# Per-head variance on sixteen rows in the last three chunks of a recurrence's output norm

**Profiler page.** How to read it: one execution, slowest core, us unless ns; L and a number is a source line. 1 busy time by engine, 2 the same in 40 slices (tenths; PEclk the granted TensorE clock), 3 DMA queues, 4 the chain that set the end, 5 groups by cost and what they waited for, 6 DMA issues and landing times.

```text
span 1688.9 us, 35702 instructions
## 1 busy us (share of the span) xinstructions
PE 1557.9 (92%) x14631; PEld 1467.7 (87%) x14631; DVE 1112.2 (66%) x1671; ACT 832.0 (49%) x1432; POOL 332.6 (20%) x353
## 2 busy tenths in 40 slices
PE   7787899999999968997987999999999987899998
PEld 7774799999999967876766999999999965599998
DVE  6964476766766467886567766556665579577663
ACT  5555554455444337843444544444444434665442
POOL 0602221112111133343211111111111023121100
PEclk9985899999999979999997999999999988899999
DMA  7540155554555533330002555555555521065553
GB/s 240 176 141 1 47 179 189 186 188 150 188 175 175 184 107 122 126 125 3 4 4 88 167 175 173 185 160 178 176 174 184 188 76 63 2 195 179 188 186 125
DMA packets 67698, 235.34 MB, mean 139 GB/s; under 512 B 8272, under 2 KB 11472, under 8 KB 67536
## 3 DMA queue, kind: packets, MB, share of 16 engines
q1 hardware_dynamic: 66096, 231.31, 42.3%
q10 hardware_dynamic: 1440, 1.76, 0.4%
HBM read 230.94 MB, written 1.05 MB: 137 GB/s over the span
## 4 chain that ended last, share of the span: by engine, by line
PE 79%; DVE 11%; issue 5%; ACT 3%; POOL 1%; DMA 1%; DVEq 0%; POOLq 0%; ACTq 0%; SPq 0%
PE ps L498 77%; DVE w_lo L1878 2%; PE ps L506 1%; DVE cacc L2004 1%; DVE xraw L2261 1%; PE ps L888 1%; DVE rs L2417 1%; ACT sR L1435 1%; POOL sq L2795 0%; DVE ZZ L2385 0%; DVE sR L2693 0%; DVE sR L2677 0%; DVE sR L2115 0%; ACT w_hi L1275 0%; DVE sR L2109 0%
## 5 line engine op out<-in xcount | busy, mean ns | idle before, releaser
L1878 DVE TENSOR_TENSOR w_lo<-w_raw,w_hi 128x1024 fp32r<-128x1024 f32 x434 | 602.8, 1393 | 76.2 <-ACT w_hi L1275 76.2
L1275 ACT ACTIVATE w_hi<-w_raw 128x1024 fp32r<-128x1024 f32 x434 | 455.8, 1051 | 199.6 <-PE ps L498 188.7
L498 PE MATMUL ps<-x_hi,w_hi 128*128 128x272 f32 (+1 forms) x1800 | 523.0, 291 | 11.9 <-DVE w_lo L1878 11.8
L498 PE MATMUL ps<-x_hi,w_lo 128*128 128x272 f32 (+1 forms) x1800 | 519.3, 289 | 0.0
L498 PE MATMUL ps<-x_lo,w_hi 128*128 128x272 f32 (+1 forms) x1800 | 518.2, 288 | 0.0
L498 PEld LDWEIGHTS ps<-x_hi,w_hi 128*128 128x128 f32 x1800 | 344.5, 191 | 16.8 <-DVE w_lo L1878 12.4
L498 PEld LDWEIGHTS ps<-x_lo,w_hi 128*128 128x128 f32 x1800 | 344.0, 191 | 0.4
L498 PEld LDWEIGHTS ps<-x_hi,w_lo 128*128 128x128 f32 x1800 | 344.3, 191 | 0.0
L498 PE MATMUL ps<-f_prod_hi,w_lo 128*128 128x272 f32 (+1 forms) x880 | 251.0, 285 | 0.0
L498 PE MATMUL ps<-f_prod_hi,w_hi 128*128 128x272 f32 (+1 forms) x880 | 250.7, 285 | 0.0
L498 PE MATMUL ps<-f_prod_lo,w_hi 128*128 128x272 f32 (+1 forms) x880 | 250.2, 284 | 0.0
(11 more groups left out here) (394 smaller groups left out, 2298.6 us busy)
## 6 DMA issues: line engine op xcount, KB each, us to landing
w_raw<-w_dram SPq DMA_DIRECT2D x434, 512.0 KB, 3.5
h<-x_dram SPq DMA_DIRECT2D x4, 256.0 KB, 5.5
out_dram<-h SPq DMA_DIRECT2D x1, 1024.0 KB, 4.7
cs<-consts_dram SPq DMA_DIRECT2D x1, 704.0 KB, 7.6
cs<-consts_dram ACTq DMA_DIRECT2D x1, 552.5 KB, 3.4
cs<-consts_dram SPq DMA_DIRECT2D x1, 436.0 KB, 9.7
cs<-consts_dram SPq DMA_DIRECT2D x1, 400.0 KB, 3.2
Xc<-kcT ACTq DMA_DIRECT2D x2, 128.0 KB, 5.4
```

The lines of the kernel that those rows point to most:

```text
L498: return pe.matmul(o, lhsT, rhs, start=start, stop=stop)
L1275: act.activation(hi_at(n), raw_at(n), ACT.Copy).then_inc(s_hi, 1)
L1878: dve.tensor_tensor(lo_at(n), raw_at(n), hi_at(n).bitcast(F32), ALU.subtract).then_inc(s_lo, 1)
```

**Timings so far.**

| | us |
|---|---|
| median of three runs | 1688.48 |
| the profiled execution's own time | 1690.89 |
| its span in the profile | 1688.9 |
| PE busy | 1557.9 (92%) |
| DVE busy | 1112.2 (66%) |
| ACT busy | 832.0 (49%) |
| share of PE in the chain that ended last | 79% |
| share of DVE in it | 11% |

**Computes.**

```python
y = wkv7_scan(rh, decay.reshape(B, T, H, N), kh, vh, -kk, kk * ah)
yf = y.astype(jnp.float32)
mu = jnp.mean(yf, axis=-1, keepdims=True)            # over the 64 channels of a head
var = jnp.mean((yf - mu) ** 2, axis=-1, keepdims=True)
yn = ((yf - mu) * lax.rsqrt(var + RWKV_LN_EPS)).astype(h.dtype).reshape(B, T, D) * lnx_g + lnx_b
bonus = (jnp.sum(rh * kh * r_k, axis=-1, keepdims=True) * vh).reshape(B, T, D)
return ((yn + bonus) * g) @ w_o
```

**Change tried.** For the chunks 2, 3 and 4 (`BY_ROW = 2`) the variance is no longer produced on all 128 partitions. Eight products, one for each tile of channels, with shifted cuts of a strip matrix, add up in one PSUM bank: row h holds the variance of head h, n columns wide. ACT takes the root of n columns in place of 8n, DVE the reciprocal of n (`inverse_by_row`), and eight products with the selection matrix ET (`norm_spread`) bring it back to the channels in two PSUM banks, from which DVE multiplies (`normalised_by_row`). The gain and bias of chunks 0 and 1 (`gained(z, 0, 2)`) move from behind the last chunk's levels to between levels 3 and 4 of its inverse, with the `gains` of ACT called earlier for it. `centred(3)` moves ahead of `from_state(4)` on PE, `varied(3)` ahead of `keep(4)`, and the order of the DVE's tail is new.

```diff
--- before.py
+++ after.py
@@ -30,6 +30,7 @@
 WS = (55, 55, 54, 54, 54)
 W0 = (0, 55, 110, 164, 218)
 NW = 5
+BY_ROW = 2
 NL = 5
 LEVELS = (2, 4, 8, 16, 32)
 
@@ -92,6 +93,9 @@
     put(2, "id", s6 == t6)
     head = (s // 64 == t // 64) / 64.0
     put(2, "mean", head)
+    strip = np.zeros((P, 142))
+    strip[p, 14 + p // 64] = 1.0 / 64
+    put(2, "strip", strip)
     put(2, "centre", np.eye(P) - head)
     put(2, "eps", np.full((P, 1), 64e-5))
     put(2, "on", np.broadcast_to(~np.isin(np.arange(T2), W0), (P, T2)))
@@ -436,8 +440,8 @@
         s_kf, s_kp, s_Bf = (sem(n) for n in ("s_kf", "s_kp", "s_Bf"))
         s_fa, s_fq, s_fk, s_fr, s_fd = (sem(n) for n in ("s_fa", "s_fq", "s_fk", "s_fr", "s_fd"))
         s_e, s_lt, s_st, s_ss = (sem(n) for n in ("s_e", "s_lt", "s_st", "s_ss"))
-        s_gph, s_gpl, s_ysq, s_yg, s_yb, s_yn, s_yf, s_yh, s_yl = (
-            sem(n) for n in ("s_gph", "s_gpl", "s_ysq", "s_yg", "s_yb", "s_yn", "s_yf", "s_yh", "s_yl"))
+        s_gph, s_gpl, s_ysq, s_yg, s_yb, s_yn, s_yi, s_yf, s_yh, s_yl = (
+            sem(n) for n in ("s_gph", "s_gpl", "s_ysq", "s_yg", "s_yb", "s_yn", "s_yi", "s_yf", "s_yh", "s_yl"))
         s_rope = sem("s_rope")
         s_vw, s_qq, s_fs, s_fr2 = (sem(n) for n in ("s_vw", "s_qq", "s_fs", "s_fr2"))
         s_rel, s_bias, s_bmx, s_bex, s_brc, s_bpn, s_bpp = (
@@ -1029,8 +1033,25 @@
             def varied(c):
                 b = opened()
                 pe.wait_ge(s_ysq, c + 1)
-                ends(mm(b.ap[:, 0:KT * WS[c]], con(2, "mean", P), ysq[:, 0:KT * WS[c]]), ("yv", c))
+                n = WS[c]
+                if c < BY_ROW:
+                    ends(mm(b.ap[:, 0:KT * n], con(2, "mean", P), ysq[:, 0:KT * n]), ("yv", c))
+                else:
+                    for k in range(KT):
+                        i = mm(b.ap[:, 0:n], con(2, "strip", 142)[:, 14 - 2 * k:142 - 2 * k], ysq[:, k * n:k * n + n], k == 0, k == KT - 1)
+                    ends(i, ("yv", c))
                 closed(b, ("yv", c))
+
+            def norm_spread(c):
+
+                n = WS[c]
+                bb = [opened(), opened()]
+                pe.wait_ge(s_yi, c - BY_ROW + 1)
+                for k in range(KT):
+                    i = mm(bb[k // 4].ap[:, k % 4 * n:k % 4 * n + n], con(0, "ET", 1024)[:, k * P:k * P + P], yrs[:, 0:n])
+                ends(i, ("yw", c))
+                for z in range(2):
+                    closed(bb[z], ("yw", c, z))
 
             def bonuses(l):
 
@@ -1080,6 +1101,8 @@
                 doubled(c, 3)
                 if old:
                     result(c - 1)
+                if not new:
+                    norm_spread(NW - 3)
                 off_diagonal(c, 4)
                 if new:
                     first(c + 1)
@@ -1089,15 +1112,17 @@
                     state(c - 1)
                 doubled(c, 4)
                 values(c)
+            centred(NW - 2)
             from_state(NW - 1)
             fill(NW - 1)
-            centred(NW - 2)
+            varied(NW - 2)
             keep(NW - 1)
             updates(NW - 1)
-            varied(NW - 2)
+            norm_spread(NW - 2)
             result(NW - 1)
             centred(NW - 1)
             varied(NW - 1)
+            norm_spread(NW - 1)
 
 
             for n in range(KT):
@@ -1689,9 +1714,12 @@
             def varied(c):
                 n = WS[c]
                 act.wait_ge(s_mm, done["yv", c])
-                if c:
+                if 0 < c <= BY_ROW:
                     act.wait_ge(s_yn, 2 * c)
-                took(("yv", c), act.activation(yrs[:, 0:KT * n], psum_of("yv", c)[:, 0:KT * n], ACT.Sqrt, bias=con(2, "eps", 1)))
+                elif c:
+                    act.wait_ge(s_mm, done["yw", c - 1])
+                w = KT * n if c < BY_ROW else n
+                took(("yv", c), act.activation(yrs[:, 0:w], psum_of("yv", c)[:, 0:w], ACT.Sqrt, bias=con(2, "eps", 1)))
 
             def gains(l):
 
@@ -1730,17 +1758,17 @@
                 else:
                     gains(1)
                 off_diagonal(c, 2)
+                if not new:
+                    gains(2)
                 doubled(c, 2)
                 if new:
                     tokens("tb", c + 1)
-                else:
-                    gains(2)
                 if c > 1:
                     varied(c - 2)
+                if not new:
+                    gains(3)
                 off_diagonal(c, 3)
                 doubled(c, 3)
-                if not new:
-                    gains(3)
                 if old:
                     added(c - 1)
                 off_diagonal(c, 4)
@@ -2417,13 +2445,31 @@
                     dve.reciprocal(r, r).then_inc(s_vec, own.one())
                     dve.wait_ge(s_vec, own.n)
                     dve.tensor_tensor(y, y, v3(r, 4), ALU.mult).then_inc(s_yn, 1)
-                    if c == NW - 1:
-                        gained(z, t0, T2)
-
-            def gained(z, t0, t1):
-
+
+            def inverse_by_row(c):
+
+                dve.wait_ge(*taken["yv", c])
+                dve.reciprocal(yrs[:, 0:WS[c]], yrs[:, 0:WS[c]]).then_inc(s_yi, 1)
+
+            def normalised_by_row(c, z):
+
+                t0, n = W0[c], WS[c]
+                y = rT[:, 4 * z:4 * z + 4, t0:t0 + n]
+                dve.wait_ge(s_mm, done["yw", c])
+                dve.wait_ge(*taken["yc", c])
+                took(("yw", c, z), dve.tensor_tensor(y, y, v3(psum_of("yw", c, z)[:, 0:4 * n], 4), ALU.mult))
+
+            def gained(z, c0, c1):
+
+                t0, t1 = W0[c0], W0[c1 - 1] + WS[c1 - 1]
                 y, ks = rT[:, 4 * z:4 * z + 4, t0:t1], slice(4 * z, 4 * z + 4)
-                dve.wait_ge(s_yn, 2 * sum(w < t1 for w in W0) - (t1 == T2 and z == 0))
+                dve.wait_ge(s_yg, 4 * z + 4)
+                dve.wait_ge(s_yb, 4 * z + 4)
+                for c in range(c0, c1):
+                    if c < BY_ROW:
+                        dve.wait_ge(s_yn, 2 * c + z + 1)
+                    else:
+                        dve.wait_ge(*taken["yw", c, z])
                 dve.tensor_tensor(y, y, aT[:, ks, t0:t1], ALU.mult).then_inc(s_vec, own.one())
                 dve.wait_ge(s_vec, own.n)
                 dve.tensor_tensor(y, y, vT[:, ks, t0:t1], ALU.add).then_inc(s_yf, 1)
@@ -2484,33 +2530,42 @@
                     for k in range(4):
                         decayed(k, 1, s_fd)
                 doubled(c, 2)
+                if not new:
+                    inverse_by_row(NW - 3)
                 off_diagonal(c, 3)
                 if c == NW - 2:
                     bonuses(2)
                 if c == 0:
                     for k in range(4, KT):
                         decayed(k, 1, s_fd)
+                if not new:
+                    gained(0, 0, 2)
                 doubled(c, 3)
+                if not new:
+                    gained(1, 0, 2)
                 off_diagonal(c, 4)
                 if c == NW - 2:
                     bonuses(3)
                 if old:
                     state(c - 1)
-                if c > 1:
+                if 1 < c < NW - 1:
                     normalised(c - 2)
-            dve.wait_ge(s_yg, KT)
-            dve.wait_ge(s_yb, KT)
+            for z in range(2):
+                normalised_by_row(NW - 3, z)
             from_state(NW - 1)
-            for z in range(2):
-                gained(z, 0, W0[2])
+            inverse_by_row(NW - 2)
             for z in range(2):
                 gated_rest(0, z, 0, W0[2])
-            normalised(NW - 2)
             for z in range(2):
-                gained(z, W0[2], W0[4])
+                normalised_by_row(NW - 2, z)
+            for z in range(2):
+                gained(z, NW - 3, NW - 1)
             for z in range(2):
                 gated_rest(1, z, W0[2], W0[4])
-            normalised(NW - 1)
+            inverse_by_row(NW - 1)
+            for z in range(2):
+                normalised_by_row(NW - 1, z)
+                gained(z, NW - 1, NW)
             for z in range(2):
                 gated_rest(2, z, W0[4], T2)
 
```

**Outcome.** The edit hardly moved the run time (+0.37%).

| | before | after |
|---|---|---|
| median, us (5 runs each) | 1688.48 (1687.68 to 1694.83) | 1696.32 (1693.1 to 1697.98) |
| ratio after / before, 95% interval | | 1.0037 [1.0022, 1.0051] |
| the profiled execution's own time, us | 1690.89 | 1693.1 |
| its span, us | 1688.9 | 1691.0 |
| PE busy, us | 1557.9 | 1563.7 |

The kernel became slower, by 0.37% or 6.2 us (1688.48 x 0.0037); the two medians lie 7.8 us apart, which is inside the interval. A repetition of the same kernel beside fresh runs of the kernel before gave the same ratio. DVE (the vector engine) did lose the 7.3 us of work that the change takes away; the time did not follow.

The account below looks back on a forecast made before the run. The prediction took PE to bound the kernel but DVE its end: about 7.8 us less DVE work, partly offset by three added spreads on PE, starts the projection 3 us earlier, giving 1685.6 us (range 1682.5 to 1690.0).

Parts of the forecast that it names:

- the projection would begin 3 us earlier: At the kernel's end: the output projection starts at about 900 us instead of 902.98 us.
- The price of a spread: Three added 16-pass spreads on PE: priced like 16 passes of 1.09 us, the last at half clock about 2 us.
- Where the products stand: Last levels: result(4) stays near its place, RR's copy about 1 us earlier, a spread and centring before it.
- The new order: Chunks 0 and 1: wide multiplies and adds, some 2.5 us, move into gaps between levels; earlier DVE work might delay them.
- The tail: After result(4): DVE finishes chunks 2 and 3 at about 894.8 us; inverse 0.4, spread 2.0, six operations 2.5, split 0.4.
- The other side: Spreads and earlier DVE work delay the last level 2 us, half-clock round trip eats the rest: 1690.5 us; no separate chance.

**Why the prediction was wrong.**

The forecast was 1685.6 us (range 1682.5 to 1690.0), because the projection would begin 3 us earlier; that it would stay within 0.5% was given a chance of 0.94, and it did, on the slow side: 1696.32 us, ratio 1.0037. The part that changed is the stretch from the last chunk's first doubling product to the first product of the output projection. It grew by 4.94 us, from 38.01 to 42.95 us. Its levels' part, up to the start of the copy of the last chunk's output out of PSUM by ACT (the scalar engine), grew from 24.07 to 29.09 us; the tail behind that copy stayed at 13.9 us.

**The main cause is TensorE's (PE's) time in the 16-pass products, and in particular their stationary operand of 128 columns.** A strip (which gathers the variances in rows) or a spread (which brings the factors back to the channels) is 16 passes, each with 128 stationary and 54 moving columns; it takes 1.99 us at full clock and 3.63 us at half clock. The one wide variance product that a strip replaces, of 432 moving columns in two passes, took 0.99 us. With the change's order, waits, narrow root and narrow reciprocal all kept, and only the 16 passes replaced by two (strip) and four (spread) passes with as many columns, the stretch fell from 42.95 to 34.52 us and the kernel ran at 0.9963 [0.9949, 0.9977] of before (this kernel leaves out most of the variances). With the 16 passes kept and only the strips' stationary operand cut from 128 to 16 columns, a strip took 0.94 us, the levels' part fell from 29.09 to 25.93 us, and the kernel ran at 0.9997 [0.9984, 1.001].

Step by step:

- *The price of a spread.* The prediction took about 1.1 us for 16 passes, from the row of the token products, "128*54 128x128 x16" in 1.09 us. This term was mis-sized by 0.9 us for the spreads of chunks 2 and 3 and, as 2.0 against 3.63 us, by 1.6 us for the last one. The strip products were not counted as dearer than the wide product at all, though at full clock they cost 1.00 us more. The row that was read has 54 stationary columns and 128 moving ones, and its products write alternately to two halves of the PSUM partitions; the spreads have it the other way round, 128 stationary and 54 moving, on the full width. A price was carried over from a product of another shape. The Trainium skill, "TensorE: Matmul & The Clock Gate", section "LDWEIGHTS (loading the stationary operand)", says that a load's time goes with its columns and not with its rows, about P / 1.2 ns, which would be an estimated 107 ns for 128 columns. The traces agree: the loads of a spread come every 116 ns (1.86 us for 16), the same with 16 rows as with 128. By the same rule 16 columns would be an estimated 13 ns; the passes with 16 columns came every 59 ns, the price that their 54 moving columns also have in the wide product (0.99 us / 864 columns of both passes = 1.15 ns a column, x 54 = 62 ns). So the dearer of load and stream sets the pace, and with 54 tokens the load is the dearer. The Trainium skill's "TensorEngine Tiling (Array Packing)", section "Key Properties", says that tiles of the array work independently; the token products, at 68 ns a pass with 128 moving columns, against 147 ns that the same 128 columns would cost at 1.15 ns, are in keeping with it, but no run here isolates that.

- *Where the products stand.* The prediction let the last chunk's output stay in its place because the copy of RR (the chunk's right-hand side) would come earlier. RR came at 22.64 us into the stretch, against 19.99 us before, and ACT's copy of the output at 29.09 against 24.07 us. PE is the chain in this part: of the 22.1 us from 870.71 us to that copy, 21.25 us are pieces of PE. Against the kernel with the new order alone, whose levels' part is 22.81 us, the change adds 6.28 us. The four products are 6.24 us longer by themselves: 1.26 us (strip of chunk 2, 2.25 against 0.99), 1.99 (its spread), 1.00 (strip of chunk 3) and 1.99 (its spread). That the two sums agree is partly chance, since not every pass counts in full and other things were added. Read from one landmark of PE to the next, the change adds:

  | part of the levels | us added | what it is |
  |---|---|---|
  | strip of chunk 2, up to the next doubling | 2.09 | 1.26 the strip, 0.83 the products behind it, in the dip of the clock |
  | spread of chunk 2 | 1.94 | |
  | from there to the values (tokV, GK) | 0.90 | PE idle for 0.79 |
  | strip of chunk 3 | 0.76 | |
  | wait for RR | -0.46 | it is shorter |
  | spread of chunk 3, to the copy of the output | 1.05 | 1.99, where PE had been idle for 0.86 |
  | together | 6.28 | |

  The idle 0.79 us ended when DVE's first multiply out of chunk 2's spread was done (it began at 883.24 us, PE went on at 883.71 us): by the code, the eight PSUM banks go round in turn, and the values need the bank that this spread fills. At this place PE is idle for 0.79 to 1.04 us in every kernel with spreads and not at all in the one with the new order alone.

- *The dip of the clock.* The prediction had no term for it. It stands in the traces of all three runs whose strip of chunk 2 is 16 passes with 128 stationary columns (the change, its repetition, the kernel with the last chunk on all rows: 0.71, 0.63 and 0.82 of the full clock in the window where it fell and 0.50 or 0.51 in the next) and in none of the other four. With 16 columns it was gone, and that was worth 0.80 us.

- *The new order.* The prediction saw no gain and feared a delay. With the new order and the variance on all rows, the levels' part fell from 24.07 to 22.81 us and the kernel ran at 0.9978 [0.9964, 0.9992] of before. So the change paid in its order and lost in its products.

- *The tail.* The prediction rightly named DVE's reciprocals as what bound this end, and the last spread as running at half clock, but at 2.0 us; it took 3.63 us, from the same wrong price. The tail stayed at 13.86 us (13.94 before): DVE lost its long reciprocals and waited 3.81 us for PE instead. The prediction also let the last reciprocal follow as soon as its input was there. The root ended at 897.89 us, but DVE, in its program order, first wrote the low parts of chunks 2 and 3 and began the reciprocal at 899.42 us. With few passes the tail was 10.38 us, so the 3 us that the prediction promised are there when the products are cheap. With the last chunk alone put back on all rows the tail was 13.25 us, though its centring product ran at half clock and lost 0.82 us by that; with that product at full clock as well, by row would cost an estimated 1.4 us more than it saves (0.61 + 0.82).

- *The other side.* The prediction did name extra products among the levels and a last round trip at half clock as the strongest way to slower, at 1690.5 us. That was the right mechanism with less than half its size: the projection 2 us later, where 4.94 us were measured.

What stays open: the stretch explains 4.94 of the 6.2 us, and the interval of the ratio (3.7 to 8.6 us) holds it. But the ratios and the stretches of the other kernels agree only roughly. The kernel with the last chunk on all rows has a stretch just 0.62 us shorter than the change and a ratio 5 us better (1.0007); the kernel with the new order alone is 1.25 us shorter in the stretch than before and 3.7 us faster. In single profiled executions the start of the stretch lies between 862.08 and 869.15 us, so the program ahead of it varies by up to 7 us; whether part of that goes with a kernel and not with an execution was not settled. Nor is it shown why the clock fell among the levels while PE was busy.

**What to carry to other kernels.**

Take the price of a small product from a row with the same stationary and the same moving width, not from one with the same number of passes: here 54 moving columns under 128 stationary ones cost twice what the columns alone cost. Work moved from DVE to TensorE must be priced where TensorE is the chain: a saving of 7.3 us of DVE bought nothing, while the levels' part grew by 6.28 us through four products, a dip of the clock and a wait for a PSUM bank. When a change bundles a new order with a new method, time the order alone: here it was worth keeping without the rest.

**What the runs showed of the hardware that was not expected.**

- The rows of the stationary operand are free: a spread from 16 rows and one from 128 rows both took 1.99 us.
- The clock can fall while PE is busy. In the change it was 0.71 between 872 and 874 us and 0.50 between 874 and 876 us, with PE busy 2.00 of 2 us in both; in the 2 us ahead of them PE had been busy 1.29 us at full clock. The passes that ran when it fell were the 16 of a strip, with 128 stationary and 54 moving columns. With 16 columns, at the same place in the stretch, the clock stayed at 1.00. The cause stays open.
- Work on PE just before doesn't tell when its clock falls. With the change PE was busy for all 3 us between 888 and 891 us, and the clock was still 0.95 between 894 and 897 us. With the last chunk back on all rows PE ran the same products up to the copy of the output and was busy for all 3 us between 888 and 891 us as well, yet the clock was 0.62 between 891 and 894 us. Counted from the start of the stretch and read from windows of 0.5 us, it fell at about 29.7 us there and at about 33.0 us with the change. So where the clock falls in a tail like this one changes which of its products run at half speed, and with that the tail by 0.8 us.

```profile
888.00:891.00 3.00, 3.00 (x79) 2.87 (x78) 0.49 (x1) 0.99 (x4) 0.00 (x0) 1.00 0.03 5
891.00:894.00 3.00, 2.19 (x44) 1.88 (x44) 2.50 (x6) 1.49 (x4) 0.00 (x0) 1.00 0.00 0
894.00:897.00 3.00, 2.29 (x17) 1.78 (x15) 1.48 (x3) 0.95 (x2) 0.00 (x0) 0.95 0.00 0
```

The same windows with the last chunk back on all rows:

```profile
888.00:891.00 3.00, 3.00 (x84) 2.83 (x78) 1.21 (x3) 1.58 (x4) 0.00 (x0) 1.00 0.03 5
891.00:894.00 3.00, 1.88 (x10) 0.50 (x2) 2.77 (x6) 0.88 (x3) 0.00 (x0) 0.62 0.00 0
894.00:897.00 3.00, 1.78 (x2) 0.50 (x2) 0.00 (x0) 1.46 (x4) 0.00 (x0) 0.50 0.00 0
```
